# Branch and output projections as plain fp32 products, and five more buffers in the ring from the linear attention's values on

## The edit

`branch` and `out` are made by `tokens` like the gates: ScalarE's ten `top` copies for them, the ten low parts on VectorE and GpSimd, and the low halves of the activations go. `ys_high` becomes `ys_copy`, a plain copy to float32, after which TensorE may start. The five buffers that held rounded halves at some time join the ring: two (`highs`) right after `gv`, so that `gl0` on has ten slots, and three more from the last branch panel, the first `out` panel and the fourth `up` panel on, as linear attention and attention give them up.

```diff
-LAST_SLOTS = [LATE_SLOTS[(UP - LATE + i) % RING_LATE] for i in range(RING_LATE)]
-for i in range(5):
-    LAST_SLOTS.insert(4 + 2 * i, HIGH_SLOTS + i)
+def late_slots():
+    waiting, order = [0, HIGH_SLOTS + high_slot(PAN["gv"]), 3, HIGH_SLOTS + high_slot(PAN["gv"] + 1), 4, 5, 6, 7, 1, 2], []
+    opened = {21: HIGH_SLOTS + 2, 22: HIGH_SLOTS + 3, 29: HIGH_SLOTS + 4}
+    for i in range(len(LATE_PANELS)):
+        order.append(opened[i] if i in opened else waiting.pop(0))
+        waiting.append(order[-1])
+    return order
...
+LATE_PANELS = list(range(LATE, UP)) + LAST_LOADS
+LATE_SLOTS = late_slots()
...
-        ys_hi = [tiles(s5_r[:, 512 * i:512 * i + 512], NB) for i in range(NBR)]
-        ys_lo = [tiles(v, NB) for v in (mb_r, s5_r[:, 2048:2560], s5_r[:, 1536:2048])]
+        ys = [tiles(r_s5[:, 512 * i:512 * i + 512], NB) for i in range(NBR)]
...
                 elif BEFORE[p] is not None:
                     panel_free(sp, BEFORE[p])
+                elif HIGH_SLOTS <= slot(p) < HIGH_SLOTS + HIGHS:
+                    panel_free(sp, next(q for q in SPLIT[-2:] if high_slot(q) == slot(p) - HIGH_SLOTS))
+                elif slot(p) == SLOTS - 1:
+                    sp.wait_ge(pv_done, 1)
                 elif slot(p) >= HIGH_SLOTS:
-                    panel_free(sp, [q for q in SPLIT if high_slot(q) == slot(p) - HIGH_SLOTS][-1])
+                    acc_read(sp, ACC["o"] + 1)
...
-            low_part(pool, LOW_BY_POOL[4], low_pool)
-
             pool.wait_ge(pv_done, 1)
             pool.dma_start(xown, x[TILE:T, :]).then_inc(xown_here, 16)
-            for p in LOW_BY_POOL[5:]:
-                low_part(pool, p, low_pool)
...
+            def ys_copy(i, n, scaled):
                 acc_read(act, n)
                 if scaled:
                     for a in range(NB):
-                        act.activation(ys_hi[i][:, a], acc(n)[:, P * a:P * a + P], ACT.Copy, scale=col("gla_g", a)
-                                       ).then_inc(ys_top, 1)
+                        act.activation(ys[i][:, a], acc(n)[:, P * a:P * a + P], ACT.Copy, scale=col("gla_g", a)
+                                       ).then_inc(acc_out[n % 4] if a == NB - 1 else ys_part, 1)
                 else:
-                    copy(ys_hi[i].rearrange("p a t -> p (a t)"), acc(n)[:, :], ys_top)
+                    copy(ys[i].rearrange("p a t -> p (a t)"), acc(n)[:, :], acc_out[n % 4])
...
-            top(PAN["branch"] + 2)
-            ys_high(1, ACC["ybT"], False)
-            top(PAN["branch"] + 3)
-            ys_high(0, ACC["yaT"], False)
-            for i, p in enumerate((PAN["branch"] + 4, PAN["branch"] + 5, PAN["out"], PAN["out"] + 1)):
-                if i < 3:
-                    act.wait_ge(grow_wide, i + 1)
-                    copy(rows_2 if i == 2 else rows[:, 0, BW * i:BW * i + BW], slow[:, :], slow_out)
-                top(p)
+            ys_copy(1, ACC["ybT"], False)
+            ys_copy(0, ACC["yaT"], False)
+            for i in range(3):
+                act.wait_ge(grow_wide, i + 1)
+                copy(rows_2 if i == 2 else rows[:, 0, BW * i:BW * i + BW], slow[:, :], slow_out)
             for i in range(2):
-                acc_read(act, ACC["mT"] + i)
-                copy(m_hi[:, 4 * i:4 * i + 4].rearrange("p a t -> p (a t)"), acc(ACC["mT"] + i)[:, :], m_top)
-            for i in range(2):
-                top(PAN["out"] + 2 + i)
+                acc_copy(ACC["mT"] + i, mT[:, 4 * i:4 * i + 4].rearrange("p a t -> p (a t)"))
...
                         tt_(merged[:, m], acc(n)[:, :], gate[:, i, m], ALU.mult).then_inc(acc_out[n % 4], 1)
                         acc_copied(dve, n)
-                        ys_low(1 - c, ACC[("ybT", "yaT")[c]], False)
-                if at < 2:
-                    lows((PAN["branch"] + 4, PAN["out"])[at], 1)
...
             for at, i in enumerate(BRANCHES):
                 acc_copied(pe, ACC[("yaT", "ybT", "oT")[i]])
+                if at == 0:
+                    pe.wait_ge(ys_part, NB - 1)
                 for c in range(2):
-                    split_tokens(ACC[f"branch{2 * at + c}"], PAN["branch"] + 2 * at, (ys_hi[i], ys_lo[i]), NB, 2 * BW,
-                                 slice(BW * c, BW * c + BW), c == 1)
+                    tokens(ACC[f"branch{2 * at + c}"], PAN["branch"] + 2 * at, ys[i], NB, 2 * BW,
+                           slice(BW * c, BW * c + BW), c == 1)
...
             for c in range(2):
-                split_tokens(ACC["out"] + c, PAN["out"] + 2 * c, (m_hi, m_lo), NK, BW, every, True,
-                             lambda half: acc_copied(pe, ACC["mT"] + half))
+                tokens(ACC["out"] + c, PAN["out"] + 2 * c, mT, NK, BW, every, True,
+                       lambda half: acc_copied(pe, ACC["mT"] + half))
```

More of the change, by code:

```diff
@@ L77 @@
 RING_LATE = 2 * RING
-LATE_SLOTS = (0, 3, 4, 5, 6, 7, 1, 2)
 UP, DOWN = PAN["up"], PAN["down"]
@@ L93, with high_slot @@
                for i in range(len(s))}
-LAST_SLOTS = [LATE_SLOTS[(UP - LATE + i) % RING_LATE] for i in range(RING_LATE)]
-for i in range(5):
-    LAST_SLOTS.insert(4 + 2 * i, HIGH_SLOTS + i)
+def late_slots():
[5 more added lines that the diff above has]
+    return order
 def slot(p):
-    if p >= UP:
-        return LAST_SLOTS[LAST_LOADS.index(p) % len(LAST_SLOTS)]
     if p in MOD_PANELS:
         return MOD_SLOTS[MOD_PANELS.index(p)]
-    j = (p - LATE) % RING_LATE
-    return EARLY_SLOTS[p] if p < LATE else LATE_SLOTS[j]
+    return EARLY_SLOTS[p] if p < LATE else LATE_SLOTS[LATE_PANELS.index(p)]
+SPLIT = [PAN[name] + i for name, n in PANELS if name in ("u", "k", "v", "gkq", "gv") for i in range(n)]
+HIGHS = 2
+def high_slot(p):
+    return SPLIT.index(p) % HIGHS
+LATE_PANELS = list(range(LATE, UP)) + LAST_LOADS
+LATE_SLOTS = late_slots()
 SLOT_PANELS = [[p for p in LOAD_ORDER if slot(p) == n] for n in range(SLOTS)]
@@ L113 @@
 BEFORE = {p: panels[i - 1] if i else None for panels in SLOT_PANELS for i, p in enumerate(panels)}
[L117 to L123, removed]
 HIGH_BEFORE = {p: next((q for q in reversed(SPLIT[:i]) if high_slot(q) == high_slot(p)), None)
                for i, p in enumerate(SPLIT)}
-LOW_BY_POOL = [p for p in SPLIT if PAN["gkq"] <= p < LATE or
-               p >= LATE and (p - PAN["branch"]) % 2]
+LOW_BY_POOL = [p for p in SPLIT if p >= PAN["gkq"]]
 LOW_BY_DVE = [p for p in SPLIT if p not in LOW_BY_POOL]
@@ L323, in build_program @@
         mtmp, junk, xown = r_tmp[:, 0:1024], r_tmp[:, 0:1024], r_tmp[:, 1024:2048]
-        ys_hi = [tiles(s5_r[:, 512 * i:512 * i + 512], NB) for i in range(NBR)]
-        ys_lo = [tiles(v, NB) for v in (mb_r, s5_r[:, 2048:2560], s5_r[:, 1536:2048])]
+        ys = [tiles(r_s5[:, 512 * i:512 * i + 512], NB) for i in range(NBR)]
         merged, ytmp = r_ph[:, 0:1024], r_ph[:, 1024:2048]
-        m_hi, m_lo = (tiles(r2_r[:, 1024 * i:1024 * i + 1024], NK) for i in range(2))
+        mT = tiles(r2[:, 0:1024], NK)
         x1, h2n, h2 = r2[:, 2048:3072], r2[:, 3072:4096], tiles(r2[:, 0:1024], NK)
@@ L367, in build_program @@
         p_ready = sem("p_ready")
-        ys_top, ys_split = sem("ys_top"), sem("ys_split")
-        m_top, h2_first, h2_part = sem("m_top"), sem("h2_first"), sem("h2_part")
+        ys_part, h2_first, h2_part = sem("ys_part"), sem("h2_first"), sem("h2_part")
         grow_wide = sem("grow_wide")
@@ L444, in high_at @@
         def high_at(p):
-            n = high_slot(p)
-            v, at = (highs, n) if n < HIGHS else (r1_r, n - HIGHS) if n < HIGHS_LATE - 1 else (kv_r, 1)
-            return v[:, PW * at:PW * at + PW]
+            return highs[:, PW * high_slot(p):PW * high_slot(p) + PW]
         def panel(p, width):
@@ L644, in top @@
                     panel_free(act, HIGH_BEFORE[p])
[L645 to L648, removed]
                 copy(high_at(p), panel_at(p), high_ready)
@@ L852, in _ @@
             filler = {0: ("gl0", "rows7", "kt"), 1: ("gl1", "f7"), 2: ("gl2",), 3: ("gl3", "gelu"), 4: ("gl4", "o"),
-                      5: ("gl5", "root", "top0"), 6: ("top1",)}
+                      5: ("gl5", "root")}
             for i in range(HA + 1):
@@ L867, in _ @@
                         folded(7)
-                    elif part.startswith("top"):
-                        top(PAN["branch"] + int(part[3]))
                     else:
@@ L873, in _ @@
                     side_copy(pt_use(i - 1), probT[:, (i - 1) % 2])
-            def ys_high(i, n, scaled):
+            def ys_copy(i, n, scaled):
                 acc_read(act, n)
@@ L879, in ys_high @@
                     for a in range(NB):
-                        act.activation(ys_hi[i][:, a], acc(n)[:, P * a:P * a + P], ACT.Copy, scale=col("gla_g", a)
-                                       ).then_inc(ys_top, 1)
+                        act.activation(ys[i][:, a], acc(n)[:, P * a:P * a + P], ACT.Copy, scale=col("gla_g", a)
+                                       ).then_inc(acc_out[n % 4] if a == NB - 1 else ys_part, 1)
                 else:
```

(9 more changed lines are left out.)

## The program it belongs to

```python
h = rmsnorm(x, mix_pre_g) * (1 + scale) + shift          # adaLN from c
proj = h @ w_in        # q k v, indexer, s5 input, linear attention q k v r, gates gl
y_a = dsa_attention(...)      # indexer, top-128 keys per query, softmax
y_b = s5_mixer(...)           # complex diagonal scan, GLU
y_c = gla_mixer(...)          # chunked gated linear attention, rmsnorm, silu(r)
ys = jnp.stack([y_a, y_b, y_c], axis=2)                   # three of width 512
branch = jnp.einsum('btie,ied->btid', ys, w_branch)       # 3 x (512 -> 1024)
merged = jnp.sum(sigmoid(gl) * branch, axis=2)
y = merged @ w_out                                        # 1024 -> 1024
x = x + gate * rmsnorm(y, mix_post_g)
h = rmsnorm(x, ffn_pre_g) * (1 + scale) + shift
u = causal_dwconv(h @ w_up, conv_w, conv_b)               # 1024 -> 2 x 2816
g, val = split(u);  y = (gelu(g) * val) @ w_down          # 2816 -> 1024
x = x + gate * rmsnorm(y, ffn_post_g)
```

## Baseline

| | us |
|---|---|
| median of 3 runs | 487.65 (486.57 to 494.52) |
| the profiled execution, its own time | 490.28 |
| its slowest core (core 6), span | 488.5 |
| spans of the 8 cores | 477.1 to 488.5 |
| TensorE busy in the span | 421.1 (86%) |
| VectorE, ScalarE, GpSimd busy | 237.0, 173.0, 110.5 |
| granted TensorE clock, mean by core | 0.918 to 0.946 |

### Profiler output for the unedited kernel

One profiled execution on the slowest core, in us unless ns is written; L12 is line 12 of the kernel. 1 busy time (PEld: TensorE's weight loads), 2 busy tenths in 40 slices (PEclk: granted clock), 3 DMA queues, 4 the chain that ended last, 5 costly groups with the idle time before them and its releaser, 6 DMA issues.

```text
span 488.5 us, 5773 instructions; the slowest of 8 cores (477.1 to 488.5 us)
## 1 busy us (share of the span) xinstructions
PE 421.1 (86%) x2204; PEld 237.4 (49%) x2204; DVE 237.0 (49%) x570; ACT 173.0 (35%) x257; POOL 110.5 (23%) x116
## 2 busy tenths in 40 slices
PE   0649999958989976999987999999869599999995
PEld 0415667835666725776532454547547222333431
DVE  2799833994499958010131131135793402444631
ACT  6640444402440122352336236566715311111210
POOL 3690089550100007330220000003654000000000
PEclk9957998996989997979998899999988798999999
DMA  8996543693342685332399999555487999999800
GB/s 246 331 344 233 172 174 99 247 210 135 146 113 87 174 248 181 112 123 111 138 297 333 346 343 322 199 178 209 172 284 266 320 346 361 342 329 323 292 0 21
DMA packets 16715, 108.80 MB, mean 223 GB/s; under 512 B 2128, under 2 KB 2272, under 8 KB 4400
## 3 DMA queue, kind: packets, MB, share of 16 engines
q1 hardware_dynamic: 14560, 103.03, 62.7%
q0 software_dynamic: 1536, 4.48, 3.3%
q10 hardware_dynamic: 592, 0.94, 0.7%
HBM read 106.60 MB, written 1.57 MB: 221 GB/s over the span
## 4 chain that ended last, share of the span: by engine, by line
PE 65%; DVE 15%; DMA 11%; issue 4%; ACT 3%; SPq 1%; ACTq 0%; DVEq 0%
PE bank L1469 61%; DMA h_lo<-panels 5%; DMA ring<-panels 4%; PE bank L1584 2%; DVE ring_r L486 2%; DMA r<-x 1%; DVE r_tmp L978 1%; DVE h_lo_r L1104 1%; PE bank L1974 1%; DVE r_tmp L976 1%; DVE r_tmp L977 1%; DVE r_tmp L979 1%; ACT highs_r L630 1%; DVE r_kv L1102 1%; SPq L503 1%
## 5 line engine op out<-in xcount | busy, mean ns | idle before, releaser
L1469 PE MATMUL bank<-h_hi_r,highs_r 128*128 128x512 f32 x80 | 36.0, 450 | 13.5 <-DVE ring_r L486 8.0
L486 POOL TENSOR_TENSOR ring_r<-ring,highs_r 128x2048 fp32r<-128x2048 f32 x5 | 22.7, 4556 | 95.0 <-ACT highs_r L630 95.0
L1469 PE MATMUL bank<-ring,r_s 128*128 128x512 f32 x80 | 36.4, 604 | 4.3 <-DMA ring<-panels 3.8
L1469 PE MATMUL bank<-ring,r 128*64 128x512 f32 (+3 forms) x136 | 39.8, 573 | 0.0
L1430 DVE TENSOR_SCALAR r_s<-bank,cols_sb 128x64 f32<-128x64 f32 x44 | 12.1, 337 | 46.1 <-PE bank L1469 46.0
L1469 PE MATMUL bank<-h_hi_r,ring_r 128*128 128x512 f32 x80 | 34.4, 430 | 0.0
L1469 PE MATMUL bank<-h_lo_r,highs_r 128*128 128x512 f32 x80 | 34.4, 430 | 0.0
L630 ACT ACTIVATE highs_r<-ring 128x2048 fp32r<-128x2048 f32 x13 | 24.8, 1908 | 20.4 <-DMA ring<-panels 11.8
L1469 PE MATMUL bank<-highs_r,h_hi_r 128*128 128x512 f32 (+1 forms) x72 | 29.8, 413 | 0.0
L1469 PE MATMUL bank<-highs,r 128*64 128x512 f32 (+1 forms) x80 | 28.9, 636 | 0.0
L1469 PE MATMUL bank<-highs_r,h_lo_r 128*128 128x512 f32 (+1 forms) x72 | 28.2, 392 | 0.0
(11 more groups left out here) (395 smaller groups left out, 873.0 us busy)
## 6 DMA issues: line engine op xcount, KB each, us to landing
ring<-panels SPq DMA_DIRECT2D x58, 1024.0 KB, 9.0
h_hi<-panels SPq DMA_DIRECT2D x12, 1024.0 KB, 10.0
h_lo<-panels SPq DMA_DIRECT2D x12, 1024.0 KB, 9.8
r<-panels SPq DMA_DIRECT2D x6, 1024.0 KB, 12.2
highs<-panels SPq DMA_DIRECT2D x6, 1024.0 KB, 9.1
r<-x SPq DMA_DIRECT2D x4, 512.0 KB, 8.0
r_kv<-panels SPq DMA_DIRECT2D x2, 1024.0 KB, 13.6
u_dram<-r_u POOLq DMA_DIRECT2D x1, 1024.0 KB, 4.9
```

The lines of the kernel that those rows point to most:

```text
L486: eng.tensor_tensor(low_at(p), panel_at(p), high_at(p).bitcast(F32), ALU.subtract).then_inc(signal, 1)
L1469: ins = pe.matmul(dst, w, moving, start=start, stop=stop, **kw)
```

## Forecast, written ahead of the run

TensorE's work plus its waits were taken to bound the kernel, busy 421.1 of 488.5 us. +3.6 +1.5 -1.09 -5.05 = -1.0 us, from the median 487.65 to 486.7; range 484.0 to 490.5, some 0.83.

## Timing with the edit

The edit hardly moved the run time (-0.32%).

The changed kernel takes 485.46 us in the median, the kernel before 486.87 us in runs on the same chip. The ratio is 0.9968, with a 95% interval of 0.9953 to 0.9983: about 1.6 us faster, 0.8 to 2.3. The forecast was 1.0 us faster. Within 2% this is no change, but it is clear of zero. The ratios leave out executions in which one die was slow at a lower granted clock, and the single executions of the two late merge kernels further down, in which six and four of the eight cores stood at 0.81 for over 100 us, are read on core 4, which had none of it.

A forecast was written before the change was run, and what follows sets the result against it.

The forecast's parts named there:

- Plain column halves, +0.60 each: Branch products on TensorE: a column half goes from 2.89 to 3.49 us, six halves cost +3.6 us.
- `out` 14.1 us, +1.5: Output products on TensorE: plain takes 14.1 us against 12.62 split, of which 2.7 us ran at 1.2 GHz; +1.5 us.
- The start, -1.09, and no more: Ahead of the first branch product: TensorE's wait for VectorE's subtraction goes whole, limited by its own last attention product; -1.09 us.
- The gate rows' wait stays: TensorE's 1.3 us wait for ScalarE's gate rows copy stays, since it stands behind the copy of `yaT`.
- The merge, 7.11 to 2.06 us: Between last branch product and `out`: without low halves on VectorE and GpSimd the merge is on time; -5.05 us.
- The sum: Whole kernel: +3.6 +1.5 -1.09 -5.05 = -1.0 us, giving 486.7 us; chance as summed 0.52.
- The ring, 0: Added load buffers: both TensorE load waits between 200 and 300 us stay; 0 us, bounds -5.5 and +2.6.
- Rival 1: Branch and `out` stage: 1.2 GHz pieces behind remaining waits, net +0.7 to +2.4 us, 488.4 to 490.0; chance 0.25.
- sign of being wrong: Wrong if `up` waits for loads, merge wait exceeds 3 us, clock drops below 1.00 at 337-380 us, or `gl1` wait shrinks.
- Rival 2: Branch and `out` stage: granted clock falls to 0.81, net +1.9 to +8.2 us, 489.5 to 495.8; chance 0.10.
- Rivals 3 and 4: Load waits go, -6.5 us, 481.2, chance 0.06; merge stays late from another cause, +5, 492.7, chance 0.03.
- the loss of 5.1 us on TensorE: Plain branch and output products on TensorE's path: +3.6 and +1.5 us, together +5.1 us.

The follow-up runs named there:

- late merge kernels: Changed kernel with dead VectorE work before the last branch's gate multiplication, without and with dead TensorE products; first `mT` transpose to end of `out` 22.26 and 19.85 us.
- third experiment: Changed kernel with ring as before and only the `out` products split, their four low parts on VectorE; ratio to the kernel before 0.9920.
- fifth experiment: Changed kernel with one ScalarE swap, the first gate rows copy ahead of the copy of `yaT`; ratio to the kernel before 0.9923.
- second experiment: Kernel before, products still split, with the five low parts GpSimd made moved to VectorE; ratio 0.9876.
- sixth experiment: Kernel before with low parts all on VectorE, gate rows copied first, first branch product reordered, second out panel's low part made earlier; ratio 0.9803.
- first six experiments: Ring undone 0.9969; split, low parts on VectorE 0.9876; only `out` split 0.9920; dead GpSimd work, time not compared; gate rows first 0.9923; split tuned 0.9803.

## Review

### Why the prediction was right, point by point

- *Plain column halves, +0.60 each.* 0.65 with a gap before them (3.54 against 2.89), and 0.66 back to back (3.43 against 2.77); +3.9 for the six where the sum had +3.6. Nearly right, from the row of `glu`.
- *`out` 14.1 us, +1.5.* 13.90 and +1.3, since back-to-back products took 3.43 us a group where the sum had 3.49. What it would cost against a split `out` at full clock is 2.5 (third experiment); the forecast's +1.5 holds only because the kernel before made the first 2.7 us of `out` at the low clock.
- *The start, -1.09, and no more.* The first branch product now follows at once, 0.07 us before the modelled end of the product ahead of it: -1.16.
- *The gate rows' wait stays.* 1.27 in both. The fifth experiment shows its cause to be the order on ScalarE.
- *The merge, 7.11 to 2.06 us.* -5.05 was forecast; branch products end at 363.23 and `out` starts at 365.23, 2.00: -5.11. Of the cause, GpSimd and VectorE in each other's way, the prediction had only two slow additions beside GpSimd's work; it is now shown from two sides: moving the low parts away from GpSimd ends it with the split form kept, and putting GpSimd's operations back brings the slow additions back alone.
- *The sum.* +3.9 +1.3 -1.2 -5.1 = -1.1, against -1.0. The branches cost 0.3 more than forecast and `out` 0.2 less; that these two nearly cancel is luck.
- *The ring, 0.* Shown by undoing it: 0.9969 against 0.9968. The two load waits were to stay unchanged; on the profiled cores they went from 5.0 to 6.2 us, within what the cores of one execution differ by. The prediction's reason for the ring (the second `gr` panel stands ahead in the queue) fits the trace; its words that `gl1` waits for the loads ahead and not for a buffer hold for that load alone, as those loads had themselves waited for a slot.
- *Rival 1, half clock in the stage.* It happened, on three of eight cores, at the size of 1.7 us (21.3 against 19.6 us for the stage), and not on core 3, the slowest of the profile; the kernel's time still came out below the forecast. The prediction's own sign of being wrong, a clock below 1.00 between 337 and 380 us, thus held on three cores and not on the slowest; it should have said that such a piece falls on some cores in each execution.
- *Rival 2, 0.81 in the stage.* Not seen on any core; the page's clock row has nines from 278 to 375 us. In `up` the kernel before had 0.81 for 15.1 us on its slowest core and for 4.7 to 15.2 us on all the others; the changed one had none, here its slowest core:

```profile
388.20:480.40 92.20, 89.69 (x538) 28.66 (x534) 33.64 (x147) 13.70 (x29) 0.00 (x0) 1.00 0.66 228
```

So the spans of the two profiled executions (488.5 and 483.8 us) differ by more than the change is worth. The profiles of the second and the sixth experiment, both split, show no 0.81 either, so the plain form is not needed for it to be absent. There is no trace of the kernel before from the timed rounds. Whether such pieces make up the 0.6 us between the forecast (1.0) and the measured 1.6, or the stage, which is 1.3 to 1.5 us shorter on other cores than core 6, stays open; the interval of 0.8 to 2.3 holds both numbers.

- *Rivals 3 and 4, no load waits and a late merge all the same.* Neither came: the two load waits stand, and every addition of the merge takes 0.69 us.

What the prediction left unsaid is the larger thing: it weighed the change against the kernel before, and took the loss of 5.1 us on TensorE as the price of ending the late merge. The late merge had a cheaper end, and the prediction's own text had the cause, two engines that exclude each other.

### What to carry to other kernels

When one engine sets the time, a change that takes 64 us from the other three and adds 5 to that one has to be paid for by waits, so list them with their causes first, and ask of each whether an edit of order ends it at no cost: here moving five operations from GpSimd to an idle VectorE, and three swaps, gave 9.6 us where the rewrite gave 1.6. Price a plain and a split form from rows of the same kernel at the same clock, as the low clock behind a wait hides the split form's advantage. More buffers help only a load that waits for one: here the load that TensorE waited for was issued 24 us ahead of its landing, behind others that came all at once. When a load is late, follow the queue back to where the DMA engines stood idle, here from 234 to 239 us, and ask which slot held it there; a buffer that comes behind that point in the queue changes nothing.

### What the runs showed of the hardware

A wait of 1.27 us on TensorE was followed by 3.4 us at 1.2 GHz on three of eight cores in the changed kernel, on two in the kernel before and on five in the second experiment, and on none with the wait gone; which core it falls on is not explained by any run here. A wait of 4.86 us came with 6.8 us at 1.2 GHz, and with none when 3.5 us of it were filled with dead products, though 1.42 us stayed empty. A granted clock of 0.81 stood in `up` for 4.7 to 15.2 us on all eight cores of one profile of the kernel before, and on no core of the changed kernel or of the first six experiments. GpSimd's five plain float32 operations took 18.99 us, 3.8 each; its low parts of the same size, with a rounded result, had taken 4.6.
